# Feed-forward products on unnormalised rows, with the root factor applied behind the accumulator, and sums of squares on GpSimd

### What does this kernel compute?

```python
x = x + 0.5 * _swiglu(_rmsnorm(x, norm_g[l, 0]), w_ffn_in[l, 0], w_ffn_out[l, 0])
h = _rmsnorm(x, norm_g[l, 1])
...
x = x + y
x = x + 0.5 * _swiglu(_rmsnorm(x, norm_g[l, 2]), w_ffn_in[l, 1], w_ffn_out[l, 1])
...
return _rmsnorm(x, final_g), states
```

### What does the change do?

The rows that enter a feed-forward are x times the gain, without the root factor. The factor is multiplied into the gate block where it leaves PSUM, ahead of silu, and into the gated block behind the product with the up block. ScalarE squares chunk by chunk; GpSimd adds the squares of the first chunks (up to the sixth chunk, or behind a feed-forward the seventh), and one pair of mean matmuls takes the sum, one more each chunk left. For norms 0, 2, 3 and 5 these matmuls stand inside the first up part, ahead of its seventh step. For norm 3 the rows are made within the last down parts of feed-forward 1. The banks of the up and down parts are exchanged so that the mean has banks 0 and 1 in the first part. At the start three semaphores of the input are merged into others. The core of the diff:

```diff
+        sq_sum = h_raw[:, 3]
...
+        def up_bank(m):
+
+            return 4 * (1 - m % 2) if m < 12 else 4 * (m % 2)
+
+        def down_bank(c, p):
+
+            return 2 * (c % 2) + (4, 0)[p]
...
                 pe.wait_ge(up_free, 24 * f + c + 1 + i * 4)
+                if m == 1:
+                    pe.wait_ge(rms_ready, r + 1)
                 for k in range(NK):
                     if m == 0:
                         pe.wait_ge(h_ready, NK * r + k + 1)
+                        if k == 6:
+                            pe_mean(pe, r)
                     for ab in range(2):
-                        mm = product(4 * u + 2 * ab, hi[:, ab, k], lo[:, ab, k], h_hi[:, k], h_lo[:, k],
+                        mm = product(up_bank(m) + 2 * ab, hi[:, ab, k], lo[:, ab, k], h_hi[:, k], h_lo[:, k],
                                      k == 0, k == NK - 1)
...
-                    mm = product(2 * (c % 2), hi[:, k], lo[:, k], g_hi[:, k], g_lo[:, k], k == 0, k == n - 1)
+                    mm = product(down_bank(c, p), hi[:, k], lo[:, k], g_hi[:, k], g_lo[:, k], k == 0, k == n - 1)
...
-            def mean(c, moved):
-
-                pe.wait_ge(sq_ready, NK * (r + 1) + c + 1 + moved)
-                for s in range(2):
-                    mm = pe.matmul(ps[:, 6 + s, 0:HALF], const("mean"), sq[c % 2][:, HALF * s:HALF * s + HALF],
-                                   start=(c == 0), stop=(c == NK - 1), skip_group_check=True)
-                mm.then_inc(sq_used, 1)
...
                 down(DOWN_AT[1], 1, 0)
                 down(DOWN_AT[1] + 1, 1, 0)
-                pe.wait_ge(up_free, 24 * f + 24)
-                mean(0, 0)
                 with pe.Fori(0, 3) as i:
                     for j in range(2):
                         down(DOWN_AT[1] + 2 + j, 1, i * 2)
-                        mean(1 + j, i * 2)
-                mean(7, 0)
...
-                act.wait_ge(part_done, PART * f + m + 1 + i * 4)
-                act.wait_ge(gated_ready, 24 * f + c + 1 + i * 4)
-                act.activation(halves(sil[u]), banks(4 * u), ACT.Silu).then_inc(sil_ready, 1)
+                act.wait_ge(scaled_ready, NF * f + c + 1 + i * 4)
+                act.activation(sil[u], sil[u], ACT.Silu).then_inc(sil_ready, 1)
                 act_split(act, f, base, m + 2, i)
 
             for p, (k0, n) in enumerate(PASSES):
@@ -455,6 +461,8 @@
                         act_split(act, f, base, DOWN_AT[p] + j + 2)
                     if p == 1:
                         act.wait_ge(down_free, DOWN_BASE[FFN_NORM[f]] + 13 + j)
+                        if f == 1:
+                            act_hi(act, 3, j)
                         square(act, FFN_NORM[f] + 1, j)
...
+                b = up_bank(m)
+                dve.wait_ge(part_done, PART * f + m + 1 + i * 4)
+                dve.tensor_tensor(halves(sil[u]), banks(b), halves(rinv), ALU.mult).then_inc(scaled_ready, 1)
                 dve.wait_ge(sil_ready, NF * f + c + 1 + i * 4)
-                dve.tensor_tensor(halves(sil[u]), halves(sil[u]), banks(4 * u + 2), ALU.mult).then_inc(up_free, 1)
+                dve.tensor_tensor(halves(sil[u]), halves(sil[u]), banks(b + 2), ALU.mult).then_inc(up_free, 1)
                 hi = g_hi[:, ds(at, 1)].rearrange("p a t -> p (a t)")
                 dve.wait_ge(up_free, 24 * f + c + 3 + i * 4)
+                dve.tensor_tensor(sil[u], sil[u], rinv, ALU.mult).then_inc(ghi_ready, 1)
+                dve.wait_ge(ghi_ready, 2 * (NF * f + c) + 1 + i * 8)
                 dve.tensor_scalar(hi, sil[u], 1.0, None, ALU.mult).then_inc(ghi_ready, 1)
-                dve.wait_ge(ghi_ready, NF * f + c + 1 + i * 4)
+                dve.wait_ge(ghi_ready, 2 * (NF * f + c) + 2 + i * 8)
                 dve.tensor_tensor(g_lo[:, ds(at, 1)].rearrange("p a t -> p (a t)"), sil[u], hi.bitcast(F32),
                                   ALU.subtract).then_inc(gated_ready, 1)
                 dve_split(dve, f, base, m + 2, i)
...
-                    dve.scalar_tensor_tensor(out=halves(x[:, c]), in0=banks(2 * (c % 2)), scalar=0.5,
+                    dve.scalar_tensor_tensor(out=halves(x[:, c]), in0=banks(down_bank(c, p)), scalar=0.5,
                                              in1=halves(x[:, c]), op0=ALU.mult, op1=ALU.add).then_inc(down_free, 1)
+                    if p == 1 and f == 1:
+                        dve.wait_ge(down_free, DOWN_BASE[r] + 13 + c)
+                        dve_raw(dve, 3, c)
                     if p == 0 or c < 6:
                         dve_split(dve, f, base, m + 2)
+                    if p == 1 and f == 1:
+                        dve_lo(dve, 3, c)
...
+        ADDS = [6 if r in AFTER_FFN else 5 for r in range(7)]
+        ADDS_AT = [sum(ADDS[:r]) for r in range(7)]
+        MEAN_BANK = [0 if r in FFN_NORM else 6 for r in range(7)]
+
         def square(act, r, c):
             if c >= 2:
-                act.wait_ge(sq_used, NK * r + c - 1)
+                act.wait_ge(acc_ready, ADDS_AT[r] + min(max(1, c - 2), ADDS[r]))
             act.activation(sq[c % 2], x[:, c, :], ACT.Square).then_inc(sq_ready, 1)
+
+        def pool_squares(po, r):
+
+            for c in range(1, ADDS[r] + 1):
+                po.wait_ge(sq_ready, NK * r + c + 1)
+                if c > 1:
+                    po.wait_ge(acc_ready, ADDS_AT[r] + c - 1)
+                po.tensor_tensor(sq_sum, sq[0] if c == 1 else sq_sum, sq[c % 2], ALU.add).then_inc(acc_ready, 1)
+
+        def pe_mean(pe, r):
+
+            n, b = ADDS[r], MEAN_BANK[r]
+            if r > 0:
+                pe.wait_ge(down_free, DOWN_BASE[r])
+            pe.wait_ge(acc_ready, ADDS_AT[r] + n)
+            for c in range(n, NK):
+                v = sq_sum if c == n else sq[c % 2]
+                if c > n:
+                    pe.wait_ge(sq_ready, NK * r + c + 1)
+                for s in range(2):
+                    mm = pe.matmul(ps[:, b + s, 0:HALF], const("mean"), v[:, HALF * s:HALF * s + HALF],
+                                   start=(c == n), stop=(c == NK - 1), skip_group_check=True)
+            mm.then_inc(sq_used, 1)
+
+        def act_hi(act, r, c):
+
+            act.wait_ge(hraw_ready, NK * SPLIT_NORM.index(r) + c + 1)
+            act.copy(h_hi[:, c], h_raw[:, c % 3]).then_inc(hhi_ready, 1)
+
+        def dve_raw(dve, r, c):
+
+            if c >= 3:
+                dve.wait_ge(h_ready, NK * r + c - 2)
+            dve.tensor_scalar(h_raw[:, c % 3], x[:, c, :], gain(r, c), None, ALU.mult).then_inc(hraw_ready, 1)
+
+        def dve_lo(dve, r, c):
+
+            dve.wait_ge(hhi_ready, NK * SPLIT_NORM.index(r) + c + 1)
+            dve.tensor_tensor(h_lo[:, c], h_raw[:, c % 3], h_hi[:, c].bitcast(F32), ALU.subtract).then_inc(h_ready, 1)
...
         def act_norm(act, r):
             if r == 0:
                 act.wait_ge(x_copied, KTILES)
                 act.wait_ge(x_taken, KTILES)
             if r not in AFTER_FFN:
-                if r > 0:
-                    act.wait_ge(down_free, DOWN_BASE[r])
                 for c in range(NK):
+                    if r > 0:
+                        act.wait_ge(down_free, DOWN_BASE[r] - 3 + c // 2)
+                    act_hi(act, r, c)
                     square(act, r, c)
-            act.wait_ge(sq_used, NK * (r + 1))
-            act.activation(halves(rinv), banks(6 if r in AFTER_FFN else 0), ACT.Sqrt, bias=const("eps")).then_inc(rms_ready, 1)
-            if r in SPLIT_NORM:
-                q = SPLIT_NORM.index(r)
-                for c in range(NK):
-                    act.wait_ge(hraw_ready, NK * q + c + 1)
-                    act.copy(h_hi[:, c], h_raw[:, c % 4]).then_inc(hhi_ready, 1)
-            if r == 1:
-                act.wait_ge(esplit_hi, 1)
-                act_even_split(act, 1)
             if r in FFN_NORM:
                 f = FFN_NORM.index(r)
                 act.wait_ge(split_hi, PART * f + 1)
                 act_split(act, f, FFN_STEP[f], 1)
+            act.wait_ge(sq_used, r + 1)
+            act.activation(halves(rinv), banks(MEAN_BANK[r]), ACT.Sqrt, bias=const("eps")).then_inc(rms_ready, 1)
+            if r == 1:
+                for c in range(NK):
+                    act_hi(act, r, c)
+                act.wait_ge(esplit_hi, 1)
+                act_even_split(act, 1)
 
         def pe_norm(pe, r):
-            if r in AFTER_FFN:
-                return
-            if r > 0:
-                pe.wait_ge(down_free, DOWN_BASE[r])
-            else:
-                pe.wait_ge(x_copied, KTILES)
-                pe.wait_ge(x_taken, KTILES)
-            for c in range(NK):
-                pe.wait_ge(sq_ready, NK * r + c + 1)
-                for s in range(2):
-                    mm = pe.matmul(ps[:, s, 0:HALF], const("mean"), sq[c % 2][:, HALF * s:HALF * s + HALF],
-                                   start=(c == 0), stop=(c == NK - 1))
-                mm.then_inc(sq_used, 1)
+            if r not in FFN_NORM:
+                pe_mean(pe, r)
...
+                dve.sem_inc(up_free, 2)
```

(75 more changed lines are left out.)

### What does the profiler show before the change?

One profiled execution on the slowest core, in us unless ns is written; L12 is line 12 of the kernel. 1 busy time (PEld: TensorE's weight loads), 2 busy tenths in 40 slices (PEclk: granted clock), 3 DMA queues, 4 the chain that ended last, 5 costly groups with the idle time before them and its releaser, 6 DMA issues.

```text
span 2723.2 us, 44701 instructions
## 1 busy us (share of the span) xinstructions
PE 2541.9 (93%) x18982; PEld 2314.0 (85%) x18982; DVE 915.1 (34%) x1356; ACT 612.1 (22%) x885; POOL 310.1 (11%) x432
## 2 busy tenths in 40 slices
PE   7999998999998999998999998997987778999997
PEld 7999997997777999998999997674554567999997
DVE  4322334323424332334332332003644323332332
ACT  3211213222212211222211221003543202211212
POOL 0000000401220000000000002106766500000000
PEclk9999999998899999999999998896999889999998
DMA  4223212203023223212223221311207623223220
GB/s 161 80 79 107 81 58 82 95 32 103 28 81 97 88 71 115 81 59 93 93 70 112 66 78 48 135 47 52 74 29 223 183 49 106 93 70 100 79 76 35
DMA packets 220758, 232.12 MB, mean 85 GB/s; under 512 B 14649, under 2 KB 207466, under 8 KB 220424
## 3 DMA queue, kind: packets, MB, share of 16 engines
q1 hardware_dynamic: 209088, 199.53, 23.3%
q0 software_dynamic: 10912, 28.48, 3.3%
q10 hardware_dynamic: 624, 2.23, 0.2%
HBM read 220.89 MB, written 13.55 MB: 86 GB/s over the span
## 4 chain that ended last, share of the span: by engine, by line
PE 89%; DVE 5%; POOL 2%; ACT 2%; issue 1%; DMA 0%; POOLq 0%; DVEq 0%; SPq 0%; ACTq 0%
PE ps L352 59%; PE ps L960 6%; PE ps L946 4%; PE ps L933 2%; PE ps L926 2%; PE ps L1832 2%; PE ps L1062 1%; POOL ring L1702 1%; PE ps L1906 1%; DVE ns L573 1%; PE ps L1917 1%; PE ps L1935 1%; PE ps L385 1%; PE ps L2051 1%; PE ps L551 1%
## 5 line engine op out<-in xcount | busy, mean ns | idle before, releaser
L352 PE MATMUL ps<-h_hi,w_split 128*128 128x272 f32 x5632 | 942.5, 289 | 35.2 <-DVE h_lo L590 30.9
L352 PEld LDWEIGHTS ps<-h_hi,w_split 128*128 128x128 f32 x5632 | 800.8, 190 | 37.7 <-issue 37.7
L352 PE MATMUL ps<-h_lo,w_split 128*128 128x272 f32 x2816 | 586.9, 290 | 0.0
L352 PE MATMUL ps<-g_hi,w_split 128*128 128x272 f32 x2816 | 476.4, 290 | 0.0
L352 PEld LDWEIGHTS ps<-h_lo,w_split 128*128 128x128 f32 x2816 | 445.3, 190 | 0.0
L352 PEld LDWEIGHTS ps<-g_hi,w_split 128*128 128x128 f32 x2816 | 399.7, 189 | 1.8
L423 ACT CAST w_split<-ring 128x2048 fp32r<-128x2048 f32 (+2 forms) x148 | 247.7, 1673 | 388.7 <-PE ps L352 388.7
L430 DVE TENSOR_TENSOR w_split<-ring,w_split 128x2048 fp32r<-128x2048 f32 (+2 forms) x152 | 305.1, 2007 | 48.4 <-ACT w_split L423 48.2
L352 PE MATMUL ps<-g_lo,w_split 128*128 128x272 f32 x1408 | 291.6, 288 | 0.0
L466 DVE TENSOR_TENSOR ns<-ns,ps 128x544 f32<-128x544 f32 x88 | 63.5, 722 | 678.0 <-ACT ns L444 678.0
L444 ACT ACTIVATE ns<-ps 128x544 f32<-128x544 f32 x88 | 55.0, 625 | 786.4 <-PE ps L352 786.3
(11 more groups left out here) (390 smaller groups left out, 2237.9 us busy)
## 6 DMA issues: line engine op xcount, KB each, us to landing
ring<-in_w_ffn_in_dram SPq DMA_DIRECT2D x88, 1024.0 KB, 7.4
ring<-in_w_ffn_out_dram SPq DMA_DIRECT2D x48, 768.0 KB, 4.6
ring<-in_w_in_even_dram SPq DMA_DIRECT2D x13, 1024.0 KB, 5.4
pages_t<-in_cache_nsa_kv_dram SPq DMA_DIRECT2D x80, 128.0 KB, 2.3
pages_t<-in_cache_nsa_kv_dram SPq DMA_DIRECT2D x160, 64.0 KB, 2.7
ring<-in_w_ffn_out_dram SPq DMA_DIRECT2D x16, 512.0 KB, 5.4
ring<-in_w_in_odd_dram SPq DMA_DIRECT2D x8, 768.0 KB, 5.6
pages_t<-in_cache_nsa_kv_dram POOLq DMA_DIRECT2D x48, 128.0 KB, 3.9
```

The lines of the kernel that those rows point to most:

```text
L352: mm = pe.matmul(ps[:, b + s, 0:HALF], w, v[:, HALF * s:HALF * s + HALF], start=first and q == 0, stop=last and q == 2)
```

### What were the times without the change?

| | |
|---|---|
| median of three runs | 2737.39 us (2728.23 to 2739.47) |
| the profiled execution | 2724.93 us, span 2723.2 us, mean granted clock 0.957 |
| TensorE matmuls busy | 2541.9 us (93%) |
| VectorE busy | 915.1 us (34%) |
| ScalarE busy | 612.1 us (22%) |
| GpSimd busy | 310.1 us (11%) |
| chain that ended last | TensorE 89%, VectorE 5%, GpSimd 2%, ScalarE 2% |
| the line of the feed-forward matmuls (L352) in that chain | 59% |
| TensorE's wait at L352 for the first rows of h | 30.9 us in 4 waits |

### Did it help?

Faster: a run takes 1.6% less time than it did.

| | before | after |
|---|---|---|
| median | 2732.99 us (2728.23 to 2739.47, 4 runs) | 2689.61 us (2685.95 to 2697.4, 4 runs) |
| ratio | 1 | 0.9844, 95% interval 0.9809 to 0.9878 |
| profiled execution, its span | 2724.93 us, 2723.2 us | 2691.06 us, 2689.0 us |
| mean granted TensorE clock | 0.957 | 0.952 |

A forecast was written before the change was run, and what follows sets the result against it. TensorE was taken to set the time where the change acts. 22 us from the tails and 27 us from the heads, with the added VectorE passes hidden, gave 2737 - 49 = 2688 us, range 2668 to 2714.

The forecast's parts named there:

- The tails: Behind every feed-forward's down products: six mean pairs of 0.92 us leave TensorE's stream, 4 x 6 x 0.92 = 22 us.
- The heads: Start of each feed-forward: first product earlier; net 9 us each for 1 and 3, 6 for 0, 3.5 for 2, together 27.
- 3 to 4 us are given back: First up product in the heads: sums on GpSimd with three mean pairs stretch it by some 3 to 4 us.
- the adding: Head of feed-forward 3: start some 10 us earlier, stretch 3 to 4 us, net put at 9 us.
- its seventh step: Seventh step of the first up product: waits for five sums on GpSimd, estimated at 1.8 us per sum of 544.
- three mean pairs inside the product: First up product: three mean pairs, with the wait for GpSimd's sums, stretch it by some 3 to 4 us.
- The rival: Up products: longer accumulator chain frees banks and weight buffers late, 88 waits of 1 us, about 2776 us; slower-end chance 0.04.
- the 6 us that the prediction counted: VectorE's work per up product, about 6 us beside TensorE's 12 us; two added passes, about 1.4 us, counted as hidden.

### Why was the prediction right, and which term was off?

The main cause is that mean matmuls, and the waits around them, left TensorE's own stream at both ends of the feed-forwards, in two independent parts of about equal size: 22.4 us in the four tails and 20.5 us in the four heads, 42.9 us together. The head of a feed-forward runs from the end of the stage before to the end of its first eight down parts, the tail from there to its last down product; both are read from the chain of the profiled executions. The medians moved by 43.4 us.

- **The tails: right in mechanism and in size.** The prediction counted six mean pairs of 0.92 us in each of four feed-forwards, 22 us. The tails became 5.6 us shorter each, 22.4 us in all (749.95 to 727.50 us). With the pairs put back in three tails, those three, and only those, became 5.6 us longer and the kernel took 2712.36 us. With only the sums behind the feed-forwards moved to GpSimd, the tails lost the same 22.4 us and the kernel took 2705.87 us, 0.9901 of before (0.9863 to 0.994).
- **The heads: right in mechanism, too large in size.** The prediction had the first product of feed-forward 3 some 10 us earlier, since its rows would follow the split of its weights directly and no longer wait for mean, root and reciprocal; it starts 7.4 us behind the mixer's last product instead of 17.8, which is 10.4 us. It then said that 3 to 4 us are given back; the stretch from the first product to the head's end grew by 3.6 us (218.86 to 222.46). The step that failed is the adding: 10 less 3 to 4 is 6 to 7, and the prediction wrote a net of 9 for feed-forwards 1 and 3, 6 for feed-forward 0 and 3.5 for feed-forward 2, 27 us (the four add up to 27.5). Measured were 6.5 and 6.8, 4.2 and 3.0, together 20.5 us. With the mean pairs put back in three tails and the heads left as changed, the heads keep 19.8 us.
- **What left ahead of the first product.** Before, the 17.8 us ahead of feed-forward 3 held 2.35 us of wait for squares, 7.86 us of mean products and 7.58 us of wait for root, reciprocal and the first rows; after, they are one wait of 7.38 us for the weight split and the first rows. So the wait directly ahead of the product changed its cause and hardly its length (30.9 us in all four heads before, 30.3 us after); the gain of 10.4 us is the mean products and the wait ahead of them.
- **Why the first product is longer: one of two reasons held.** The prediction let its seventh step wait for five sums on GpSimd, and counted three mean pairs inside the product. The mean pairs are most of it: 2.94 us of the 3.6 us ahead of feed-forward 3, with 0.4 us of wait for rows. No wait for the sums shows: the fifth sum ends at 2271.07 and the mean pairs start at 2272.06, right behind the sixth step. With the sums cut to 16 of 544 columns the three heads gained only 0.5, 1.0 and 0.75 us, 2.2 us together, which is what the sums cost, and the mean pairs still took 2.75 us. Half clock at the beginning is no part of the loss: the granted clock is 0.51 in the first 4.5 us of that product before and 0.56 in the first 4.8 us after (1 is the level of 2.4 GHz, 0.5 that of 1.2), behind waits of 7.6 and 7.4 us.
- **The sums do slow VectorE, but mostly under TensorE's cover.** A gain row (VectorE's multiplication of a chunk by the gain) takes 0.50 us alone and about 1.6 us beside a sum, a low part 0.72 alone and 1.88 us beside two; where one sum overlaps it, VectorE's instruction ends some 0.3 us behind GpSimd's. With the small sums the gain rows' mean fell from 913 to 534 ns. The Trainium skill, "SBUF — State Buffer", section "Who interferes with whom", has a rule for this: a VectorE instruction in a two-port mode contends with GpSimd for the port pair that they share, whoever issues first has it for the whole instruction, and the other blocks; a VectorE instruction with two inputs in SBUF contends with a GpSimd instruction that reads SBUF. By that rule the added time should be about what is left of the sum, and the trace comes near it (a gain row that begins 0.03 us into a sum of 1.37 us takes 1.64 us, so 1.14 us are added where 1.34 us were left). It cost little: TensorE ran the first 16 or so matmuls at about 0.226 us each, 2.7 us for a step of twelve, while the low parts of the second and third chunk came 1.1 and 2.2 us behind the one before.
- **The rival did not come.** The way to a slower end was that the longer chain from accumulator to free bank holds up each of the 88 up products. VectorE's work per up product is 5.6 us of 12 us (56.02 us in ten), near the 6 us that the prediction counted. Without the two multiplications by the root factor heads and tails take 1661.60 us, with them 1661.07 us, and the kernel took 2691.79 us against 2689.61 us: they are hidden. The change also exchanged PSUM banks and merged three semaphores; no run takes these alone. TensorE's wait at the beginning of the first tail is 1.07 us before and after.
- **Why the total fitted so closely: in part luck.** The forecast took 49 us off 2737; measured were 43.4 us off 2733, a median with one more run of the kernel before. The heads' excess of 6.5 us was mostly met by that median, 4.4 us lower. It is chance too that the medians moved by as much as the stretches, since the stretches that the change does not touch vary by more than the difference.

The profiled spans show less than the medians, 34.2 us, since the even mixer was 5.1 us and the odd mixer 3.5 us longer in the one profiled execution after. Their code is unchanged, and in four further kernels with the same mixers the even mixer took 368.8 to 373.1 us and the odd one 590.4 to 593.5 us. The granted clock in the last third of the even mixer was 0.84 after and 0.88 before; with the sums behind the feed-forwards moved alone it was 0.88 as well, and that stretch was 4.7 us shorter than before (108.62 and 113.28 us), so the clock's mean does not account for all of it. What else moves these stretches stays open.

### What carries over to other kernels?

Where one engine's stream sets the end, count its side work by the pitch of the main work in the chain: pairs of 0.92 us between products of 7.52 us were worth what they measured, and the engine that took them over had idle time there. A factor per row could be applied behind the accumulator at no cost here, where the evicting engine was busy 5.6 us of 12 us, and then the product need not wait for the norm; but what is left of the reduction inside the first product is paid there in full (2.94 us), and the next wait, here the weight split, then sets the start. When a gain is written as an earlier start less a stretch, carry exactly that difference into the sum.

### What did the runs show of the hardware that was not expected?

Unchanged stretches far from the change moved by up to 10 us of 374 (even mixer, 368.76 to 378.63 us) and 7 us of 590 (odd mixer, 586.67 to 593.54 us) from one kernel to another, together about as much as the interval of the ratio is wide (0.9809 to 0.9878 of 2733 us, 19 us), while the four tails with the same code agreed within 0.03 us in sum over four kernels. Differences below 10 us between such kernels are better read from the stretches that the edit touches than from medians.
